# x tile 0 loaded first, preparation on Pool, weight units loaded and split in another order

### What is the reference?

```python
h = rms_norm(x, norm_pre_mix)
lru_u, lru_y, q, k, v, g_lru_pre, g_attn_pre = split(h @ w_in)
g_lru, g_attn = sigmoid(g_lru_pre + b_gate[:D]), sigmoid(g_attn_pre + b_gate[D:])
# branch A: causal convolution of width 4, gates, linear recurrence over the sequence
u = conv4(lru_u) + conv_b
r, i = sigmoid(blockdiag(u, w_rg) + b_rg), sigmoid(blockdiag(u, w_ig) + b_ig)
log_a = -8 * r * softplus(-lru_lambda)
b = sqrt(-expm1(2 * log_a)) * (i * u)
_, s = associative_scan(lambda l, r: (l[0] * r[0], r[0] * l[1] + r[1]), (exp(log_a), b), axis=1)
lru_out = s * gelu(lru_y)
# branch B: attention over a window of 128 frames, with ALiBi and sinks
attn_out = sliding_window_sink_attention(q, k, v, attn_sinks)
merged = g_lru * (lru_out @ w_lru_br) + g_attn * (attn_out @ w_attn_br)
x = x + rms_norm(merged @ w_out, norm_post_mix)
h = rms_norm(x, norm_pre_ffn)
x = x + rms_norm((silu(h @ w_ffn_gate) * (h @ w_ffn_up)) @ w_ffn_down, norm_post_ffn)
# D_MODEL 1024, SEQ 1024, D_RNN 1280, 16 heads of 64 (4 for k and v), D_FF 2816, all float32
```

### What was edited?

Eight things are changed. The load of x tile 0 goes ahead of the parameters and the first weight pieces, and the orders on ScalarE and VectorE follow it. The preparation of the recurrence's constants goes from VectorE to Pool, but for a reciprocal and two functions of ScalarE. TensorE's warm-up has 14 multiplications and not 24. The queue takes units `lru` 0 to 5 ahead of units of `ga0` and `gl0`, and six of `attn` and `out` ahead of `lru` 8, and eight `lru` units have other places. ScalarE splits `lru` 0 and 1 in step 9 and `lru` 2 and 3 ahead of the last decay. The own rows of x (`x_own`) are loaded in the recurrence and not behind `lru` 7, and the second norm row as the last load. The rows of two attention groups are scaled on VectorE and not on Pool. TensorE runs the second `y2` unit ahead of the first scores and the second `gl0` unit ahead of the second.

```diff
@@ places and order of the loads
-LO_AT[KR - 1] = [U["gate", KR - 2] + 1] + 3 * [U["gate", KR - 1] + 1]
+LO_AT[KR - 1] = [U["gate", KR - 2] + 1] + 2 * [U["gate", KR - 1] + 1] + [U["lru", 1] + 1]
...
-ONCE = {U["lru", k]: k for k in range(ONCE_X + 2)}
+ONCE = {U["lru", k]: (k + 2) % ONCE_X for k in range(ONCE_X)}
+ONCE.update({U["lru", ONCE_X + 2 + i]: ONCE_X + i for i in range(2)})
...
-for _unit in [("attn0", 0), ("attn0", 1), ("attn0", 2), ("lru", 8), ("lru", 9)]:
-    QUEUE.remove(U[_unit])
-    QUEUE.insert(QUEUE.index(U["lru", 6]), U[_unit])
+def ahead(units, of):
+    for unit in units:
+        QUEUE.remove(U[unit])
+        QUEUE.insert(QUEUE.index(U[of]), U[unit])
+ahead([("lru", 0), ("lru", 1), ("lru", 2)], ("ga0", 0))
+ahead([("lru", 3)], ("ga0", 2))
+ahead([("lru", 4), ("lru", 5)], ("gl0", 0))
+ahead([("attn0", 0), ("attn0", 1), ("attn0", 2)], ("lru", 6))
+ahead([("attn1", 2), ("attn1", 3), ("out", 0)], ("lru", 8))
+ahead([("attn0", 3), ("attn1", 0), ("attn1", 1)], ("lru", 8))
...
-WARM_UP = 24
+WARM_UP = 14
@@ SyncE
-            sync.dma_start(par[:], par_d).then_inc(par_loaded, 16)
             for k in range(KD):
...
-                if k < 2:
-                    first_part(k)
+                if k == 1:
+                    sync.dma_start(par[:], par_d).then_inc(par_loaded, 16)
+                    first_part(0)
+                    first_part(1)
                 if k == 2:
                     rest(0)
                     rest(1)
                 sync.dma_start(x_raw[:, k % XS, :], x_d[k]).then_inc(x_loaded[k], 16)
             for n in QUEUE:
                 weights(n)
+            sync.dma_start(g_post[:, 1, :], rows_d[:, 3 * D:4 * D].broadcast_to([P, D])).then_inc(g_last_loaded, 16)
@@ Pool
-                pool.wait_ge(uc_lo_made, max(tile for tile, _, _ in NEAR[j]) + 1)
+                last = max(tile for tile, _, _ in NEAR[j])
+                pool.wait_ge(uc_hi_made, last + 1)
...
+                for third, part in ((0, 0), (2, 0), (1, 1)):
+                    if part:
+                        pool.wait_ge(uc_lo_made, last + 1)
...
+            prepare()
+            pool.wait_ge(x_loaded[4], 16)
             pool.dma_start(eye[:], eye_d).then_inc(eye_loaded, 16)
...
+            pool.wait_ge(u_out, KR)
+            pool.dma_start(x_own[:], x_own_d).then_inc(x_own_loaded, 16)
...
-            for g in range(KV):
+            for g in range(2):
...
-            pool.wait_ge(unit_done, done("lru", 7))
-            pool.dma_start(x_own[:], x_own_d).then_inc(x_own_loaded, 16)
             pool.wait_ge(pv_done, KV)
-            pool.dma_start(g_post[:], rows_d[:, 2 * D:4 * D].rearrange("o (b c) -> o b c", b=2)
-                           .broadcast_to([P, 2, D])).then_inc(g_post_loaded, 16)
+            pool.dma_start(g_post[:, 0, :], rows_d[:, 2 * D:3 * D].broadcast_to([P, D])).then_inc(g_post_loaded, 16)
@@ TensorE
-                            if i == 0 and k == 0:
-                                pe.wait_ge(part_lo_made, s + 1)
+                            if k == 0 and i < 2:
+                                pe.wait_ge(part_lo_made if i else part_hi_made, s + 1)
...
             own_unit("y2", 0)
+            own_unit("y2", 1)
             scores(0)
-            own_unit("y2", 1)
             pe.wait_ge(dve_out, 3)
             own_unit("gl0", 0)
             turn_y(0, 8, 0)
+            own_unit("gl0", 1)
             scores(1)
@@ ScalarE
+                if s == KR - 1:
+                    hi_upto(U["lru", 1] + 1)
                 conv_hi(s)
...
-            for k in range(KD):
-                if k < 2:
-                    part_hi(k)
+            for k in range(KD):
+                if k == 1:
+                    part_hi(0)
+                    part_hi(1)
+                    x_own_in(0)
...
             rate(KR - 1)
             branch_gate(0)
+            hi_upto(U["lru", 3] + 1)
             decay(KR - 1)
...
             own_out("y2", y_f[:, D:D_RNN])
-            hi_upto(U["lru", 0] + 1)
             exps(2)
             exps(3)
             branch_gate(2)
-            hi_upto(U["lru", 1] + 1)
             probs_hi(0)
-            hi_upto(U["lru", 2] + 1)
@@ VectorE
+                if g >= 2:
...
+                    tt(rows, rows, stat[:, g, 5, :].rearrange("p (a o) -> p a o", o=1).broadcast_to([P, GRP, KEYS]),
+                       ALU.mult).then_inc(probed, 1)
...
-            prepare()
             for k in range(KD):
-                if k < 2:
-                    part_lo(k)
+                if k == 0:
+                    part_lo(0)
+                    part_lo(1)
+                if k == 4:
+                    dve.wait_ge(prep_done, 2)
+                    nc.vector.reciprocal(sp[:, 2, :], sp[:, 0, :]).then_inc(prep_done, 1)
...
             lru_split(0, slice(0, 8))
-            lo_upto(U["lru", 0] + 1)
             softmax_out(3)
-            lo_upto(U["lru", 1] + 1)
             probs_lo(0)
             lo_upto(U["lru", 2] + 1)
...
+            dve.wait_ge(g_last_loaded, 16)
             gained(2, out_f, g_post[:, 1, :])
```

More of the change, by code:

```diff
@@ L200 @@
 N_PARAMS = _at
-WARM_UP = 24
+WARM_UP = 14
 FILL = 7
 FIRST = 2 * P
-PREP_STEPS = 17
+PREP_STEPS = 26
 def build(nc, x_d, x_own_d, par_d, rows_d, alibi_d, eye_d, w_d, wg_d, out_d):
@@ L286, in build @@
         lru_hi = at("lru_hi", [P, KR, OWN], F32R, reg_mix)
-        lru_lo = [at("lru_lo0", [P, 8, OWN], F32R, reg_rstd), at("lru_lo1", [P, KR - 8, OWN], F32R, reg_mix + 4 * D_RNN)]
+        lru_lo = [at("lru_lo0", [P, 8, OWN], F32R, reg_y), at("lru_lo1", [P, KR - 8, OWN], F32R, reg_mix + 4 * D_RNN)]
         lru_f = h_own
@@ L350, in build @@
         part_loaded = [sem(f"part_loaded{s}") for s in range(2)]
+        g_last_loaded = sem("g_last_loaded")
         part_hi_made, part_lo_made = sem("part_hi_made"), sem("part_lo_made")
         alibi_made = sem("alibi_made")
-        zeroed, prep_act, prep_dve = sem("zeroed"), sem("prep_act"), sem("prep_dve")
+        zeroed, prep_act, prep_done = sem("zeroed"), sem("prep_act"), sem("prep_done")
         row_made, x_tok_made = sem("row_made"), sem("x_tok_made")
@@ L472, in mix @@
             def mix(j):
-                pool.wait_ge(uc_lo_made, max(tile for tile, _, _ in NEAR[j]) + 1)
+                last = max(tile for tile, _, _ in NEAR[j])
+                pool.wait_ge(uc_hi_made, last + 1)
                 if j:
                     pool.wait_ge(unit_done, done("gate", max(i for i in NEAR if i < j)))
-                for third, part in enumerate((0, 1, 0)):
+                for third, part in ((0, 0), (2, 0), (1, 1)):
+                    if part:
+                        pool.wait_ge(uc_lo_made, last + 1)
                     row = third * STACK
@@ L482, in mix, with prepare, chain, times @@
                         row += n
+            def prepare():
+                count = [0]
+                def chain(ins):
+                    count[0] += 1
+                    ins.then_inc(prep_done, 1)
+                    pool.wait_ge(prep_done, count[0])
+                def times(out, x, y):
+                    chain(nc.gpsimd.tensor_tensor(out, x, y, ALU.mult))
+                def scaled_by(out, x, c):
+                    chain(nc.gpsimd.tensor_scalar(out, x, c, None, ALU.mult))
+                def plus(out, x, c):
+                    chain(nc.gpsimd.tensor_scalar(out, x, c, None, ALU.add))
+                s, e, s2, poly = [sp[:, i, :] for i in range(4)]
+                pool.wait_ge(par_loaded, 16)
+                scaled_by(half_b[:], col("b_rg", 0, 2 * KR), 0.5)
+                pool.wait_ge(prep_act, 2)
+                plus(s, e, 2.0)
+                count[0] += 1
+                pool.wait_ge(prep_done, count[0])
+                times(s, e, s2)
+                times(s2, s, s)
+                scaled_by(poly, s2, 1.0 / 17)
+                for m in (15, 13, 11, 9, 7, 5, 3):
+                    plus(poly, poly, 1.0 / m)
+                    times(poly, poly, s2)
+                plus(poly, poly, 1.0)
+                times(poly, poly, s)
+                scaled_by(poly, poly, 4.0)
+                chain(nc.gpsimd.tensor_scalar(s2, col("lam", 0, KR), -2.0, 0.0, ALU.mult, ALU.max))
+                chain(nc.gpsimd.tensor_tensor(sp2[:], poly, s2, ALU.add))
+                scaled_by(s, sp2[:], -2.0)
+                assert count[0] == PREP_STEPS
             nc.gpsimd.memset(ones[:], 1.0).then_inc(zeroed, 1)
             nc.gpsimd.memset(u_raw[:, 0:TAPS - 1], 0.0).then_inc(zeroed, 1)
+            prepare()
+            pool.wait_ge(x_loaded[4], 16)
             pool.dma_start(eye[:], eye_d).then_inc(eye_loaded, 16)
@@ L492, in _ @@
             mix(KR - 1)
+            pool.wait_ge(uc_lo_made, KR)
             pool.dma_start(x_f[:, 0:4, 0:H], rows_d[:, 0:2 * D].rearrange("o (b c) -> o b c", b=4)
                            .broadcast_to([P, 4, H])).then_inc(gate_b_loaded, 16)
+            pool.wait_ge(u_out, KR)
+            pool.dma_start(x_own[:], x_own_d).then_inc(x_own_loaded, 16)
```

(25 more changed lines are left out.)

### What did one profiled run look like?

One profiled execution on the slowest core, in us unless ns is written; L12 is line 12 of the kernel. 1 busy time (PEld: TensorE's weight loads), 2 busy tenths in 40 slices (PEclk: granted clock), 3 DMA queues, 4 the chain that ended last, 5 costly groups with the idle time before them and its releaser, 6 DMA issues.

```text
span 411.9 us, 4943 instructions; the slowest of 8 cores (404.1 to 411.9 us)
## 1 busy us (share of the span) xinstructions
PE 389.6 (95%) x1788; PEld 302.2 (73%) x1788; DVE 345.3 (84%) x386; ACT 299.8 (73%) x382; POOL 33.0 (8%) x46
## 2 busy tenths in 40 slices
PE   7899998999999999999989898899979999999893
PEld 7788986878877887878655655678767888877682
DVE  3798897897988898798965989989999999888893
ACT  3895556767768786768399779575789877777673
POOL 1000010002100010003470024010000000000000
PEclk9899998999999999999999999899999999999999
DMA  7983516224433133413978499599999999999951
GB/s 188 266 271 109 149 29 216 76 76 142 115 102 126 54 107 121 144 53 115 265 253 279 163 293 328 148 299 324 340 326 311 348 341 330 311 335 342 323 220 51
DMA packets 30616, 86.37 MB, mean 210 GB/s; under 512 B 3200, under 2 KB 10112, under 8 KB 30464
## 3 DMA queue, kind: packets, MB, share of 16 engines
q1 hardware_dynamic: 28976, 80.81, 61.4%
q0 software_dynamic: 1616, 5.24, 4.6%
HBM read 83.16 MB, written 0.52 MB: 203 GB/s over the span
## 4 chain that ended last, share of the span: by engine, by line
PE 30%; DVE 28%; ACT 19%; DMA 14%; issue 7%; SPq 0%; DVEq 0%; ACTq 0%
DVE uc L1288 8%; DMA xl_f<-w_units 7%; PE ps L547 6%; PE ps L615 6%; PE ps L616 5%; PE ps L617 5%; DMA f_raw<-w_units 5%; DVE g_i L1314 4%; DVE w_lo L1211 4%; PE ps L561 3%; DVE u_raw L1281 3%; ACT L1001 2%; ACT uc L961 2%; DVE g_i L1303 2%; ACT g_e L986 2%
## 5 line engine op out<-in xcount | busy, mean ns | idle before, releaser
L1211 DVE TENSOR_TENSOR w_lo<-w_raw,w_hi 128x1024 fp32r<-128x1024 f32 (+1 forms) x48 | 53.0, 1115 | 7.3 <-ACT w_hi L927 7.1
L927 ACT ACTIVATE w_hi<-w_raw 128x1024 fp32r<-128x1024 f32 (+1 forms) x48 | 45.2, 962 | 11.7 <-PE ps L561 5.8
L1288 DVE SCALAR_TENSOR_TENSOR uc<-u_raw,par,uc 128x1024 f32<-128x1024 f32 x30 | 38.8, 1293 | 3.1 <-ACT uc L961 2.4
L561 PE MATMUL ps<-x_hi,w_hi 128*128 128x512 f32 x128 | 40.0, 394 | 0.0
L561 PE MATMUL ps<-x_hi,w_lo 128*128 128x512 f32 x128 | 39.8, 392 | 0.0
L561 PE MATMUL ps<-x_lo,w_hi 128*128 128x512 f32 x128 | 39.8, 392 | 0.0
L561 PEld LDWEIGHTS ps<-x_hi,w_hi 128*128 128x128 f32 x128 | 23.8, 188 | 5.8 <-DVE w_lo L1211 0.6
L561 PEld LDWEIGHTS ps<-x_lo,w_hi 128*128 128x128 f32 x128 | 24.1, 188 | 5.4
L561 PEld LDWEIGHTS ps<-x_hi,w_lo 128*128 128x128 f32 x128 | 24.1, 188 | 5.3
L961 ACT ACTIVATE uc<-u_raw,par 128x1024 f32<-128x1024 f32 x10 | 12.5, 1248 | 21.0 <-DVE u_raw L1281 21.0
L480 POOL DMA_DIRECT2D mix_hl<-uc_hl x24 | 11.6, 492 | 186.7 <-DVE uc_hl L1293 166.9
(11 more groups left out here) (272 smaller groups left out, 1018.2 us busy)
## 6 DMA issues: line engine op xcount, KB each, us to landing
w_raw<-w_units SPq DMA_DIRECT2D x48, 512.0 KB, 6.0
f_raw<-w_units SPq DMA_DIRECT2D x31, 512.0 KB, 19.2
xl_f<-w_units SPq DMA_DIRECT2D x28, 512.0 KB, 18.2
x_f<-w_units SPq DMA_DIRECT2D x21, 512.0 KB, 18.3
b_raw<-w_units SPq DMA_DIRECT2D x9, 512.0 KB, 8.5
x_raw<-x_t SPq DMA_DIRECT2D x8, 512.0 KB, 7.9
w_raw<-w_gates SPq DMA_DIRECT2D x10, 256.0 KB, 3.0
mix_hl<-uc_hl POOLq DMA_DIRECT2D x12, 128.0 KB, 4.7
```

What stands on the lines that cost most here:

```text
L561: last = mm(ps[:, b, :], w[:, c], x[:, k, b * 512:(b + 1) * 512], start=(k == 0 and i == 0), stop=(k == KD - 1 and i == 2))
L927: fn(shaped(hi_of(n)[:, c], n), raw_of(n), ACT.Copy).then_inc(w_hi_made, 1)
L1211: tt(shaped(lo_of(n)[:, c], n), raw_of(n), shaped(rd(hi_of(n)[:, c]), n), ALU.subtract).then_inc(w_lo_made, 1)
L1288: stt(uc[:, s % 3, :], u_raw[:, k:k + W], col("conv_w", k * KR + s), uc[:, s % 3, :], ALU.mult, ALU.add)\
```

### How fast was the old version?

| | before |
|---|---|
| time, median of 2 runs (us) | 415.83 (412.91 and 418.75) |
| time of the profiled execution (us) | 413.69 |
| span of the profiled core (us) | 411.9 |
| TensorE busy (us) | 389.6 (95%) |
| VectorE busy (us) | 345.3 (84%) |
| ScalarE busy (us) | 299.8 (73%) |
| GpSimd busy (us) | 33.0 (8%) |
| moved by DMA (MB) | 86.37 |
| the chain that ended last | PE 30%, DVE 28%, ACT 19%, DMA 14%, issue 7% |

### What did the forecast say?

The prediction took one transfer to bound the kernel at the start, then the VectorE and ScalarE chain. Gains of 4.0, 2.0 and 0.5 us sum to 6.5, from 413.7 to about 407 us, between 402 and 413.

### What happened to the run time?

| | before | changed |
|---|---|---|
| time, median (us) | 417.95 (412.58 to 421.37, 10 executions) | 442.47 (436.31 to 450.69, 11 executions) |
| time of the profiled execution (us) | 413.69 | 437.68 |
| mean granted clock of TensorE in that execution, by core | 0.986 to 0.998 | 0.907 to 0.920 |

What follows compares the result with a forecast made beforehand.

Steps and rivals of the forecast that it cites:

- one chain over VectorE and ScalarE, without slack: Ten steps of the recurrence: claimed to form a single chain over these two engines, carrying on the start's 4.0 us.
- The start, counted as 4.0 us gained: Kernel start: x tile 0 first in the queue lands near 4.5 to 5 us, first projection starts at 7 to 7.5.
- The preparation on Pool has tens of microseconds before it is needed: Recurrence's constants, prepared on Pool: claimed to be needed only tens of microseconds later; no cost counted.
- The recurrence carried the shift on: Ten recurrence steps: claimed to pass on the 4.0 us gained at the start.
- The attention, counted as 2.0 us gained: Around the attention: weight units land earlier and two splits fill ScalarE's idle gap; 2.0 us, as TensorE had little idle time.
- the strongest way to the other side: Step 9: splits wait on ScalarE for unlanded weights ahead of the decay; with a late diagonal, 416 us; no separate chance.
- Behind the last scan: Stretch behind 250 us: earlier loads and 1 MB taken out give back about 0.5 us.

### Why was the prediction wrong?

The forecast was 407 us, 6.5 us less than the profiled 413.7; the kernel took 437.7 in its profiled execution, 5.4% more than before. Several steps failed. The largest is a cost that had no term at all: TensorE's granted clock. Beside it, two gains that were counted turned into losses.

**The main cause: the granted clock.** In the measured session the changed kernel ran at 0.81 from 51 to 214 us on all eight cores of the profiled execution, and by their mean clocks (0.85 to 0.92) at least six cores had such a stretch in each of the 13 executions on record (the 11 of the table and 2 more); the profiled execution of the kernel before showed 0.99 there. A projection of 48 multiplications took 12.60 us and not 10.99, so that TensorE, not the loop over VectorE and ScalarE, set the pace, and six steps took 126.8 us and not 117.1. The changed kernel without the stretch, in a later session, spans 418.1 us, with it 435.9: 17.8 of the 24.0 us by which the profiled spans differ. Of these 17.8 us, 10.0 lie in the six steps and 7.5 in the step that waits for two weights, told below. That the clock is enough is shown inside one execution of one program (the changed kernel with the diagonal loaded first and the splits out of step 9): two cores with the stretch took 424 and 427 us, the six without it 403 to 412. The prediction had no term for the clock. It called the loop "one chain over VectorE and ScalarE, without slack" and never asked how little slack TensorE had beside it: in the kernel before it was busy for 156.9 of 160 us there, which left next to nothing for a lower clock.

The Trainium skill, "TensorE: Matmul & The Clock Gate", section "Seeing it yourself", describes a peak-current limiter that takes a die to 13/16 of the clock once a third core on it starts dense multiplications. The level agrees (0.81 here). Two other points differ, and the runs decide: the page has the whole die lowered (cores 0 to 3 are one, 4 to 7 the other), and here cores 4 and 5 alone fell, or 2 and 3 with 6 and 7; and it has the limit held while the load lasts, where here it ended after 158 us (39 to 197) with TensorE busy throughout.

**What part of the change brings it is not settled.** Call an execution high when it took 12 us or more above the lower group of its kernel. Not needed are the late diagonal (with it loaded first, 6 of 12 executions were high), the fall and rise of the clock behind it (with TensorE's idle time filled, 5 of 10), and the loss of a pause of TensorE at 63 us (with it restored, 7 of 7). All kernels that have the new start, with x tile 0 first, fewer warm-up multiplications and the preparation on Pool, were high in 31 of 56 executions of the later sessions, and in all 13 of the measured one. The kernel before was high in 7 of 49 and, by its times, 0 of 10. The chip alone does not explain this: on each of three chips the new start was high more often than the kernel before beside it, 11 of 26 against 2 of 17, 7 of 16 against 1 of 15, and 13 of 14 against 4 of 17. Where the start of a stretch was profiled it lay at 13, 39 and 51 us, ahead of most of what the change touches. That points at the start, but the kernel before falls too, and no run isolated a part of it. Nor is it known why the changed kernel itself was high every time in the measured session, with three or all four pairs of cores, and in 2 of 6 executions in a later one, with one pair.

**The start, counted as 4.0 us gained, gave 1.8.** The first multiplication came at 6.9 us (7 to 7.5 was forecast), but the sums of squares followed the projection at 32.8 us where they had at 34.6: x tile 2, behind the weights in the queue, landed at 14.25 us, and TensorE waited 1.91 us for it. The step that failed was to price the first tile's earlier landing in full, though the whole queue is one stream (its DMA share was 0.96 and 1.02 in 5 to 15 us). With the diagonal loaded first and the splits out, the first scan did come 3.6 us earlier (76.5 against 80.0), near the 4.0, but by luck: the other half came between the diagonal and the scan, which took 41.0 us and not 42.8 (41.3 to 43.4 on other cores). There Pool now starts two of its three copies of the convolved tile without waiting for the tile's lower half, a part of the diff that the list of eight changes leaves out; with that part alone put into the kernel before, the same stretch took 40.9.

**"The preparation on Pool has tens of microseconds before it is needed" was true of the constants and false of what stands behind them.** Pool loads the diagonal after the preparation, and the row of norms needs the diagonal. It was issued at 38.8 us (at 1.3 in the kernel before); with its load issued first the kernel is about 6 us faster (0.9986 of the kernel before against 1.0141, in two sessions). Pool could not even begin: the preparation needs two functions of ScalarE, which now stand behind x tile 3, so Pool stood still 15.05 us until 20.7, and its 24 steps took until 38.5:

```profile
20.66 0.83 POOL L518 TENSOR_SCALAR sp<-sp 128x10 f32<-128x10 f32 x1 [15.05 <-ACT sp L1177]
```

This turned a gain of 1.8 us at the start into a loss of 4 at the diagonal's product (41.3 against 37.2 us).

**The recurrence carried the shift on**, as forecast: without the low clock scan 0 to 6 took 116.8 us against 117.1.

**The attention, counted as 2.0 us gained, lost 4.8 instead.** From scan 6 to scan 9 the kernel before took 61.0 us and the changed one, without the low clock, 65.8. Two splits in step 9 waited for weights that are loaded only when the last unit of `y1` has freed their place: ScalarE stood still 5.9 and 1.7 us (8.8 and 2.8 at the low clock). That was the mechanism named as the strongest way to the other side, with a late diagonal beside it. But taking the splits out gains only 2 us, since a second cause of the same size stands behind it, which the prediction did not name: TensorE waits 3.0 us for a projection's weight that lands late, and runs the second `y2` unit, 1.8 us, ahead of the first scores, so that VectorE stands still 4.3 us for them; scan 6 to 9 then takes 66.4 us. The forecast priced one wait of the old chain and not what the new order of loads and of TensorE puts in its place. That the order of `y2` and the late weight are this cause is read from the trace; no run put them back.

**Behind the last scan** 0.5 us was counted as gained. The stretch took 152.4 us in the changed kernel without the low clock, 151.4 with it and 150.8 to 153.2 in its other versions, against 153.8. That fits the earlier loads, but no run separates them from the loads taken out of this stretch. With the diagonal first and the splits out, the rest of the change gains 0.6%, 2.6 us.

Together: without the low clock the changed kernel loses 1.4% (6.2 us in the profiles: 4.2 lost up to the diagonal, 1.1 and 0.3 gained up to scan 6, 4.8 lost up to scan 9, 1.4 gained behind it), and the granted clock makes up the other 4.0%.

### What carries over to other kernels?

Look at TensorE's busy share beside the chain before calling a loop bound by other engines: here it was busy for 156.9 of 160 us, and a granted clock of 0.81 was enough to make it the limit. Put the clocks of several executions, on several chips if you can, beside any comparison of a few per cent. When work moves to an idle engine, ask when its inputs are made, and ask for every instruction that stands behind it in that engine's order, above all its DMA issues; load small constants first. Place a split ahead of the instruction that waits for its unit only if the place it is loaded to is free a transfer's length before. When one wait is taken away, look for the next one that ends just behind it: here 7.6 us of waits gave back 2.

### What did the runs show of the hardware?

Pool's operations on 128x10 numbers took 0.8 to 1.2 us each while VectorE was busy, and 0.20 to 0.26 once VectorE stood still, at 34.8 us (Pool's timeline, changed kernel):

```profile
32.51 1.09 POOL L518 TENSOR_SCALAR sp<-sp 128x10 f32<-128x10 f32 x1
33.69 1.02 POOL L512 TENSOR_TENSOR sp<-sp 128x10 f32<-128x10 f32 x1
34.80 0.24 POOL L518 TENSOR_SCALAR sp<-sp 128x10 f32<-128x10 f32 x1
35.12 0.20 POOL L512 TENSOR_TENSOR sp<-sp 128x10 f32<-128x10 f32 x1
```

Twelve such operations lie between 20.7 and 34.7 us. ScalarE was busy from 35.0 to 37.0 us while Pool's were short, so it is not what stretches them. With the diagonal loaded first they change within one execution: short at 35.1 us, where VectorE was idle, 1.0 to 1.3 us again from 35.8 to 40.4, where it was busy, and short from 40.5. Of the same kind of step VectorE had made one in 0.17 to 0.22 us. With Pool's wait of 15.05 us for ScalarE ahead of them, they made the diagonal late. The Trainium skill, "SBUF — State Buffer", section "SBUF: two separate sides", says that VectorE, in an instruction with two SBUF inputs for one, and GpSimd lock a shared pair of ports for a whole instruction. Lengths near VectorE's own (1.2 to 1.3 us) agree, though no run here separated the ports from other causes that go with a busy VectorE.

A stretch at 0.81 lasted 158 to 164 us wherever a profile holds both its edges: 13 to 171 us, 39 to 197 us and 39.5 to 198 us on three pairs of cores, 51 to 214 us in the changed kernel. In the second of these TensorE was busy for the whole of the microseconds around both edges. Some executions must have had more than one stretch or a longer one: some of their cores show mean clocks of 0.81 to 0.88, and they took 446 to 451 us.

The cores fell in pairs, 0 with 1, 2 with 3, 4 with 5 and 6 with 7: in each of the 56 executions in which a core's mean clock was below 0.95, its partner's was too.
